# Mean squares of the attention heads: fp32 matmuls on the squares in place of split matmuls

**Profiler page.** One profiled execution on the slowest core, in us unless ns is written; L12 is line 12 of the kernel. 1 busy time (PEld: TensorE's weight loads), 2 busy tenths in 40 slices (PEclk: granted clock), 3 DMA queues, 4 the chain that ended last, 5 costly groups with the idle time before them and its releaser, 6 DMA issues.

```text
span 459.8 us, 7252 instructions; the slowest of 8 cores (455.8 to 459.8 us)
## 1 busy us (share of the span) xinstructions
PE 442.5 (96%) x2878; PEld 369.6 (80%) x2878; DVE 296.2 (64%) x457; ACT 236.2 (51%) x403; POOL 171.2 (37%) x97
## 2 busy tenths in 40 slices
PE   5899999999999999999899999999999999999997
PEld 4879898888878899998899999999999866433332
DVE  1869756889988969789799986665455236221100
ACT  2944556777687766348677776544452126110000
POOL 0212332133023303123399999877766300000000
PEclk9699999999999999999999999999999999999999
DMA  7995462516331340259986766666995999999994
GB/s 141 348 332 164 140 230 91 138 38 169 139 122 28 127 137 8 88 186 302 342 296 247 254 222 257 222 237 229 294 327 217 299 343 344 348 348 344 354 320 187
DMA packets 18289, 103.01 MB, mean 224 GB/s; under 512 B 2208, under 2 KB 4656, under 8 KB 6992
## 3 DMA queue, kind: packets, MB, share of 16 engines
q1 hardware_dynamic: 18224, 102.53, 66.4%
q10 hardware_dynamic: 32, 0.02, 0.0%
HBM read 102.23 MB, written 0.31 MB: 223 GB/s over the span
## 4 chain that ended last, share of the span: by engine, by line
PE 74%; DVE 12%; ACT 8%; issue 3%; DMA 2%; SPq 0%; POOL 0%; DVEq 0%
PE ps L1355 23%; PE ps L1540 14%; PE ps L1356 10%; ACT p_t L661 3%; PE ps L1263 3%; PE ps L1264 2%; PE ps L1265 2%; DMA raw<-tiles 2%; PE ps L1612 2%; DVE den L980 1%; ACT k_hl L638 1%; PE ps L1247 1%; DVE q_ll L952 1%; PE ps L1248 1%; PE ps L1249 1%
## 5 line engine op out<-in xcount | busy, mean ns | idle before, releaser
L483 POOL TENSOR_TENSOR w_lo<-raw,w_hi 128x768 fp32r<-128x768 f32 (+2 forms) x47 | 119.3, 2541 | 77.0 <-ACT w_hi L559 76.5
L559 ACT ACTIVATE w_hi<-raw 128x2048 fp32r<-128x2048 f32 x47 | 89.5, 1910 | 36.7 <-PE ps L1356 32.0
L832 DVE TENSOR_TENSOR w_lo<-raw,w_hi 128x1280 fp32r<-128x1280 f32 (+2 forms) x47 | 84.9, 1809 | 28.1 <-ACT w_hi L559 28.0
L1355 PE MATMUL ps<-xg_hl,w_hi 128*128 128x384 f32 x256 | 74.7, 364 | 2.6 <-DVE w_lo L832 1.7
L1355 PE MATMUL ps<-r_hl,w_hi 128*128 128x384 f32 x256 | 74.3, 364 | 0.0
L1356 PE MATMUL ps<-r_hl,w_lo 128*128 128x192 f32 x256 | 64.4, 252 | 0.0
L1356 PE MATMUL ps<-xg_hl,w_lo 128*128 128x192 f32 x256 | 64.3, 251 | 0.0
L503 POOL TENSOR_TENSOR k_hl<-c_n,k_hl 64x512 fp32r<-64x512 f32 x16 | 20.6, 1286 | 86.2 <-ACT k_hl L638 84.7
L1355 PEld LDWEIGHTS ps<-xg_hl,w_hi 128*128 128x128 f32 x256 | 48.1, 188 | 3.6 <-DVE w_lo L832 2.2
L1356 PEld LDWEIGHTS ps<-r_hl,w_lo 128*128 128x128 f32 x256 | 48.9, 191 | 0.0
L1356 PEld LDWEIGHTS ps<-xg_hl,w_lo 128*128 128x128 f32 x256 | 48.9, 191 | 0.0
(11 more groups left out here) (244 smaller groups left out, 932.2 us busy)
## 6 DMA issues: line engine op xcount, KB each, us to landing
raw<-tiles SPq DMA_DIRECT2D x88, 1024.0 KB, 10.8
bias<-c_rows SPq DMA_DIRECT2D x8, 512.0 KB, 7.0
x_in<-x SPq DMA_DIRECT2D x2, 512.0 KB, 9.7
x_in<-x SPq DMA_DIRECT2D x1, 768.0 KB, 10.5
h<-x SPq DMA_DIRECT2D x1, 768.0 KB, 17.5
hk<-ext SPq DMA_DIRECT2D x2, 384.0 KB, 9.5
raw<-tiles SPq DMA_DIRECT2D x2, 256.0 KB, 10.0
ctemp<-consts SPq DMA_DIRECT2D x1, 480.0 KB, 10.4
```

Of the source, the lines that this page charges most:

```text
L483: G.tensor_tensor(w_lo[split_slot(t)][:, c], raw[raw_slot(t)][:, c], w_hi[split_slot(t)][:, c].bitcast(F32), ALU.subtract).then_inc(lo_poo ...
L559: A(w_hi[split_slot(t)][:], raw[raw_slot(t)][:], ACT.Copy).then_inc(w_hi_ready, 1)
L832: V.tensor_tensor(w_lo[split_slot(t)][:, c], raw[raw_slot(t)][:, c], w_hi[split_slot(t)][:, c].bitcast(F32), ALU.subtract).then_inc(lo_dve, 1)
L1355: mm(dst, st_hi, mv, start=start, stop=False)
```

**Starting point.**

| | before |
|---|---|
| time, median of 2 runs | 461.2 us (460.96 to 461.44) |
| the profiled execution: its time, its span | 461.63 us, 459.8 us |
| spans of the eight cores | 455.8 to 459.8 us |
| TensorE busy (matmuls) | 442.5 us, 96% |
| VectorE busy | 296.2 us, 64% |
| ScalarE busy | 236.2 us, 51% |
| GpSimd busy | 171.2 us, 37% |
| chain of work that ended last: TensorE, VectorE, ScalarE, issue, DMA | 74%, 12%, 8%, 3%, 2% |

**Task.**

```python
def _rmsnorm(x, g):
    xf = x.astype(jnp.float32)
    y = xf * lax.rsqrt(jnp.mean(xf * xf, axis=-1, keepdims=True) + NORM_EPS)
    return (y * g.astype(jnp.float32)).astype(x.dtype)

def _fox_attention(h, w_in, b_f, g_q, g_k, w_out):
    ...
    q = _rmsnorm(proj[..., :hw].reshape(bsz, seq, FOX_HEADS, HEAD_DIM), g_q)
    k = _rmsnorm(proj[..., hw:2 * hw].reshape(bsz, seq, FOX_HEADS, HEAD_DIM), g_k)
    ...
```

**Patch.** The squares are multiplied as they are, in fp32, by the fp32 block matrix that lies among the constants. The split of the squares on ScalarE (`c_hi`) and on VectorE (`sq_low`, `c_lo`), the fp32r copy of the block matrix and the two semaphores go; `head_sums` waits for the squares alone and has two matmuls where it had four.

```diff
                 act.wait_ge(qk_copied, i + 1)
                 A(c_sq[:], c_raw[:], ACT.Square).then_inc(qk_squared, 1)
-                act.wait_ge(qk_squared, i + 1)
-                if i == 0:
-
-                    act.wait_ge(negc_turned, 1)
-                else:
-
-                    act.wait_ge(qk_normed, i)
-                A(c_hi[:], c_sq[:], ACT.Copy).then_inc(c_hi_ready, 1)
...
-            V.tensor_copy(blk_r[:], blk)
...
-            def sq_low(i):
-                dve.wait_ge(c_hi_ready, i + 1)
-                if i:
-                    dve.wait_ge(qk_summed, i)
-                V.tensor_tensor(c_lo[:], c_sq[:], c_hi[:].bitcast(F32), ALU.subtract).then_inc(c_lo_ready, 1)
...
-            sq_low(0)
...
-            sq_low(1)
...
-                if i + 2 < PAIRS:
-                    sq_low(i + 2)
...
             def head_sums(i):
-                pe.wait_ge(c_lo_ready, i + 1)
+                pe.wait_ge(qk_squared, i + 1)
                 if i:
                     pe.wait_ge(qk_refined, 2 * i)
-                for n, part in enumerate((c_hi, c_lo)):
-                    mm(bank(2), blk_r[:], part[:, 0:T], start=n == 0, stop=n == 1)
-                    ins = mm(bank(3, 0, W), blk_r[:], part[:, T:T + W], start=n == 0, stop=n == 1)
-                ins.then_inc(qk_summed, 1)
+                mm(bank(2), blk, c_sq[:, 0:T], start=True, stop=True)
+                mm(bank(3, 0, W), blk, c_sq[:, T:T + W], start=True, stop=True).then_inc(qk_summed, 1)
```

More of the change, by code:

```diff
@@ L213, in build @@
         ones_r = sb("ones_r", [P, P], F32R)
-        blk_r = sb("blk_r", [P, P], F32R)
         masks_r = sb("masks_r", [P, MASKS], F32R)
@@ L264, in build @@
             ("x_r", [P, T], F32), ("v_r", [P, TB], F32), ("x_y2", [P, T], F32), ("pad_sb", [HEADS, T], F32))
-        c_hi, = stack(att + 19 * KB + 512, ("c_hi", [P, T + W], F32R))
-        c_lo, = stack(probs_off + 11 * KB + 32, ("c_lo", [P, T + W], F32R))
         ctemp, ext_sb, rel = stack(probs_off, ("ctemp", [P, C_ALL - C_KEPT], F32), ("ext_sb", [HEADS, HOTS], F32),
@@ L355, in build @@
             sem(n) for n in ("qk_copied", "qk_squared", "qk_summed", "qk_rstd", "qk_refined", "qk_normed"))
-        qk_part, c_hi_ready, c_lo_ready = sem("qk_part"), sem("c_hi_ready"), sem("c_lo_ready")
+        qk_part = sem("qk_part")
         k_hi_ready, k_lo_ready, q_hi_ready, q_lo_ready = (
```

**Effect.** The edit cost 0.87% of the run time.

With the change the kernel takes 465.75 us (median of 11 executions, 463.86 to 466.46) against 461.2 us before (median of 10, 460.20 to 463.67). The medians differ by 4.55 us. The ratio, taken of the means, is 1.0087, 95% interval 1.0068 to 1.0107, which is 4.0 us more (3.1 to 4.9). It is slower, by less than 2%. Executions in which some cores ran at a lower granted clock (0.81 to 0.93 on the cores concerned) are left out of every figure here, which leaves two of the run with the fp32 matmuls alone.

What follows compares the result with a forecast made beforehand. The prediction took a ring through TensorE, VectorE and ScalarE to bound the pair loop, with both branches ending together. Six turns (3.0 us) and two early pairs (1.4 us) added 4.4 to 461.2, for 465.6 us, range 461.6 to 468.6.

Steps and rivals of the forecast that it cites:

- a ring whose two branches end together: Loop over pairs: TensorE's branch and the one over ScalarE's exponentials end together at VectorE's reciprocal, 135.79 and 136.04 us.
- 0.1 us off each turn: Loop over pairs: slack taken off the 0.6 us gain in each of six turns.
- the fp32 sums take 1.15 us: Head sums on TensorE: the new fp32 matmuls over 704 columns were put at 1.15 us.
- the four split matmuls took 0.55 us: Head sums on TensorE before the change: the four split matmuls were put at about 0.55 us.
- TensorE's branch: Loop over pairs: scores, keys, head sums, outputs and dens on TensorE were to lengthen by about 0.6 us.
- the six later pairs: Loop over pairs: six turns at 0.6 us less 0.1 of slack were to add 3.0 us.
- the pause of 0.23 us before the outputs: TensorE: a change from fp32r to fp32, moving ahead of the head sums, not paid twice in the loop.
- the first two pairs: Early pairs among fp32r matmuls: 0.6 us each plus two pauses of about 0.25 make 2.2 us, 1.4 counted.
- the later stages follow TensorE: Stages after the pairs: they follow TensorE, so the 4.4 us shift should reach the kernel's end.
- the sum of 4.4 us: Whole kernel: 3.0 us from six turns and 1.4 us from two early pairs, on 461.2 us.
- The way in which it might have been faster: Loop over pairs: ScalarE's branch binds, six turns give back 0.7 us each, for 457.0 us; no separate chance given.

**Why the prediction was right, and where its steps missed.**

The main cause of the outcome: in the attention loop two branches meet at VectorE's reciprocal of the sums of the probabilities (`dens`), and the head sums stand on the one that ends last or within 0.1 us of it, TensorE's. Two fp32 matmuls over 704 columns take 1.18 us there, where four fp32r matmuls over split squares took 0.66 us. With the fp32 matmuls put in alone and the split left in place, the stretch from the first head sums to the up projection took 161.24 us, with the whole change 161.12 us, and before 157.85 us: the matmuls cost all of it.

- That the loop is a ring whose two branches end together, TensorE's and the one over ScalarE's exponentials: right. The split's branch was longer by 0.10 us a turn, that is, for each pair of heads (15.66 us with the split removed alone, 15.76 before); the prediction took 0.1 us off each turn for it. ScalarE's 0.8 us, freed, became a wait of VectorE for `dens` on TensorE: 1.1 us a turn with the change, 0.3 us with the split kept.
- That the fp32 sums take 1.15 us, because the fp32 outputs (probabilities times values) stream as many columns in 1.2 to 1.4 us: right, 1.18 us measured by doing them twice. The Trainium skill, FP8 and Floating Point Precision, section "TensorE Precision Notes", says that true fp32 takes four passes through the array. The ratio measured here is near that, 1.18 us against 0.33 us for one fp32r set over the same columns, 3.6 times; the passes themselves show in no trace here.
- That the four split matmuls took 0.55 us: the mis-sized term. They took 0.66 us (0.76 from their start to the outputs, less 0.10 of pause), since the prediction had taken the weight loader's idle time of 0.23 us off TensorE's own time. So TensorE's branch gained 0.52 us and not 0.6, a turn lost 0.43 us and not 0.5, and the six later pairs 2.4 us in place of 3.0; the first of the six lost only 0.24 us.
- That the pause of 0.23 us before the outputs is a change from fp32r to fp32, which moves in the loop and is paid twice more in each of the first two pairs: this step failed. With the change, matmuls in fp32 stand ahead of the outputs, and the weight loader shows the same 0.23 us. No pause came up ahead of the head sums, where the change of type now lies: the matmul before them steps to them in 0.23 us, in fp32 as in fp32r. The first two pairs lost 0.45 and 0.46 us, the longer sums less a little, and no pause: 0.9 us in place of the 1.4 counted.
- That the later stages follow TensorE: right, and 0.34 us came on top in the up projection, by a wait that the prediction didn't have.
- That the sum of 4.4 us fits the measured 4.0 (3.1 to 4.9), and 465.6 us the 465.75, is in part luck. The two groups of pairs were together 1.1 us too high, and they were not higher only because the prediction, with no row for it, counted 1.4 of the 2.2 us that it had added up for the first two pairs. The traces account for 3.3 us in the pairs and 0.34 us behind them; what is left to 4.0 us is less than the spread of the start and of the last stretch between cores, and stays open.
- The way in which it might have been faster, a loop bound by the branch over ScalarE with 0.7 us to win a turn: excluded. With that branch relieved alone the kernel took 0.9995 times the time before (0.9976 to 1.0013).

**What to carry to other kernels.**

Before work is moved from one engine to another, follow both branches to the instruction where they meet, and read which ended last and by how much: here a copy of 0.79 us on ScalarE was worth 0.10 us a turn, and 0.52 us more on TensorE cost 0.43. Splitting an operand for fp32r pays on TensorE as long as two short passes cost less than one in fp32 (0.66 against 1.18 us here), and the split's own cost on other engines counts only where their branch ends last. The size of a matmul group is best measured by doing it twice. The step from its start to the next group's start depends on what follows: for the same two fp32 matmuls it was 1.05 us ahead of fp32r matmuls, 1.28 us ahead of the outputs, and 1.18 us ahead of their own repetition. The weight loader's idle time beside it was no cost of its own here.

**What the runs showed of the hardware that was not expected.**

The short pause on TensorE ahead of the outputs is the same after an fp32r and after an fp32 matmul. With the split removed alone, the last 192-column fp32r matmul steps to the outputs in 0.18 us (from 101.80 to 101.98) where the same matmul steps to another one of its kind in 0.09 us (101.46 to 101.55). With the fp32 matmuls done twice it is 0.42 us (108.74 to 109.16) against 0.32 (107.56 to 107.88). That is 0.1 us in either case. The 0.23 us noted at the weight load is for the most part the loader's idle time while the matmul ahead is still running. What the 0.1 us is was not tried.

The 0.34 us in the up projection come from one wait on VectorE. Here is its timeline as the output projection ends, with the change:

```profile
208.53 0.55 DVE L1033 TENSOR_TENSOR h<-h,ps 128x384 f32<-128x384 f32 x1 [0.18 <-PE ps L1331]
209.54 0.55 DVE L1035 TENSOR_TENSOR h<-h,ps 128x384 f32<-128x384 f32 x1 [0.46 <-DVE h L1033]
```

and with the fp32 matmuls alone, the split kept:

```profile
207.27 0.55 DVE L1056 TENSOR_TENSOR h<-h,ps 128x384 f32<-128x384 f32 x1 [0.18 <-PE ps L1354]
207.93 0.55 DVE L1058 TENSOR_TENSOR h<-h,ps 128x384 f32<-128x384 f32 x1
```

The second addition follows the first by 1.01 us in place of 0.66, on all eight cores. TensorE then waits that much longer for its input, and the up projection takes 77.18 us instead of 76.82. The 0.35 us appear with the change and with the fp32 matmuls done twice (77.20), whose VectorE programs are the same, and in none of the other three runs nor before (76.82 to 76.84). So it seems to go with VectorE's program and not with the time at which the work arrives; that is argued and not shown, and whether it is the place of this instruction in the program was not tried.
